# The expert layer without sorting in device memory: rows gathered and put back by 0/1 matrices on TensorE

## What was changed

1. **Nothing is sorted in device memory.** `N2R` now lies in `nT` and stays there. For each window VectorE builds a 0/1 matrix `SEL` (128 tokens x 32 rows, for four blocks of tokens) by comparing each token's two distances to the window's first row, `DPOS`, with 0 to 31. Window starts are rounded up to multiples of 32 for each expert, so one subtraction of 32 moves `DPOS` on. `gather()` on TensorE is 16 products of `SEL` with `N2R` into bank 1; ScalarE copies them (`GROW`), VectorE transposes 32x32 blocks (`XWT`) and adds the shift (`XW`). The gather for the next window stands between a window's hidden products and its w2 products.
2. **The hidden rows** are turned by VectorE's block transpose in place of TensorE's transpose and the copy; the order of the hidden units is arranged so that the moving columns of w1 and w3 are 128 neighbours (`w13[:, :, k, P * j:P * j + P]`) instead of every fourth.
3. **Nothing is put back through device memory.** `PLACE` (32 rows x 512 tokens, four copies of it on the four groups of 32 partitions) holds the weight where a token's position is the row. `scatter` multiplies `YO` by it: 8 products for a window, each with 32 rows (one group of partitions), 128 channels and 512 tokens. Chunks 0 to 5 of channels are summed over all windows in banks 2 to 7; for chunks 6 and 7 there is no bank left, so bank 1 takes each and VectorE adds it to `xT` within the window (`placed`, `add`). After the last window VectorE adds the six banks.
4. **Three buffer pairs for w1 and w3** (`ring`, `S0`, the freed `TAIL`) and two for w2. Eight matrices are loaded ahead in place of six. w1 and w3 of expert e follow the hidden products of e - 3; w2 of e - 1 follows the last product of e - 3.
5. `dve_tables` and the two sines on ScalarE run after half of the windows; five small loads move from ScalarE's queue to GpSimd's; `TURN_ORDER` begins with chunks 6 and 7; the first three loads of the next layer wait for windows instead of the gathered rows.

```diff
-CREDITED = ("h_mm", "ht_ready", "hts_ready", "yo_act", "y_part", "merged")
+CREDITED = ("h_mm", "y_part", "h2_ready", "merged")
-TURN_ORDER = (0, 7, 1, 2, 3, 4, 5, 6)
+ADDED = 2
+TURN_ORDER = (6, 7, 5, 0, 1, 2, 3, 4)
+        IOTA32, DPOS, RID, FOLDED = DT_[:, 0:WIN], DT_[:, 32:40], DT_[:, 40:41], DT_[:, 64:64 + WIN]
+        POSROW, WROW = S1[:, 4096:5120], S1[:, 5120:6144]
+        PLACE = S1[:, 6144:7168]
+        W2_AT = (ring[:, SLAB:2 * SLAB], S1[:, 0:SLAB])
+        PAIR_AT = ((ring[:, 0:SLAB], ring[:, 2 * SLAB:3 * SLAB]), (S0[:, 0:SLAB], S0[:, SLAB:2 * SLAB]),
+                   (TAIL[:, 0:SLAB], TAIL[:, SLAB:2 * SLAB]))
...
# SyncE
+            load(1, PAIR_AT[0][1], 1, "pair0_landed")
+            sp.wait_ge(S("mix2_ready"), KD)
+            load(0, PAIR_AT[1][0], 2, "pair1_landed")
+            slot_free(1)
+            load(0, PAIR_AT[0][0], 1, "pair0_landed")
+            slot_free(2)
+            load_pair(0, pair_of(0))
+            load_w2(0, 0)
+            load(1, PAIR_AT[1][1], 2, "pair1_landed")
+            sp.wait_ge(S("transposed"), AFTER["n2_turned"] + 8)
+            load_w2(1, 1)
             sp.wait_ge(S("vector_milestone"), AFTER["tab_ready"] + 1)
-                    sp.wait_ge(S("h_mm"), CREDIT + end)
-                    load(b, 0, e)
-                    load(b, 1, e)
-                    sp.wait_ge(S("y_part"), CREDIT + end)
-                    load(b, 2, e)
+            def next_loads(e, b, half):
+                end = table(sp, ROW_END, e - 3, 1, MAXW)
+                sp.wait_ge(S("h_mm"), CREDIT + end)
+                load_pair(e, b)
+                sp.wait_ge(S("y_part"), CREDIT + end)
+                load_w2(e - 1, half)
...
# GpSimd
-                    pool.indirect_dma_start(
-                        out=sorted_d, out_offset=bass.IndirectOffsetOnAxis(ap=POS[:, 4 * k + t:4 * k + t + 1], axis=0),
-                        in_=N2R[:, t, :], in_offset=None).then_inc(S("scattered"), 16)
-                    pool.dma_start(y_d[window(start, i), :].rearrange("r (t c) -> t r c", c=256), YO).then_inc(S("y_stored"), 16)
-                pool.indirect_dma_start(out=YG[:, n, :], out_offset=None, in_=y_d[0:NASG, :],
-                                        in_offset=bass.IndirectOffsetOnAxis(ap=POS[:, n:n + 1], axis=0)) \
...
# TensorE
+            def gather():
+                for t in range(NT):
+                    for q in range(4):
+                        m = mm(PS[WIN * q:WIN * q + WIN, 1, 0:256], SEL[:, t, :], N2R[:, t, 256 * q:256 * q + 256], t == 0, t == NT - 1)
+                m.then_inc(S("g_mm"), 1)
+            def scatter(bank, q, side, alone):
+                return pe.matmul(bank, YO[WIN * q:WIN * q + WIN, P * side:P * side + P], PLACE[WIN * q:WIN * q + WIN, 0:T],
+                                 start=alone, stop=alone, skip_group_check=True)
+            def spread(bank, columns):
+                for k in range(TOPK):
+                    for t in range(NT):
+                        m = mm(PS[:, bank + k, P * t:P * t + P], columns[:, k, t:t + 1].to_broadcast([P, P]), ident[:, :], True, True)
+                m.then_inc(S("transposed"), 1)
+            gather()
+            spread(4, POSF)
+            pe.wait_ge(S("vector_milestone"), AFTER["route_done"] + 1)
+            spread(6, WTS)
...
-                                       w13[:, :, k, j::4], k == 0, k == KD - 1)
+                                   w13[:, :, k, P * j:P * j + P], k == 0, k == KD - 1)
+                    pe.wait_ge(S("sel_ready"), w + 2)
+                    pe.wait_ge(S("place_ready"), w + 1)
+                    gather()
...
+                    pe.wait_ge(S("yo_act"), w + 1)
+                    pe.wait_ge(S("g_copied"), w + 2)
+                    for side in range(2):
+                        for q in range(3):
+                            scatter(PS[:, ACC + 2 * q + side, :], q, side, False)
+                        if side:
+                            pe.wait_ge(S("h2_ready"), CREDIT + ADDED * w + 1)
+                        scatter(PS[:, 1, :], 3, side, True).then_inc(S("placed"), 1)
...
# VectorE, one window
+                step.link(dve.tensor_tensor(v3(HR, WIN), HS.rearrange("p (c j) -> p j c", j=4),
+                                            PS[:, 0, P:2 * P].rearrange("p (c j) -> p j c", j=4), ALU.mult))
+                dve.transpose(HT.rearrange("p j r -> p (j r)"), HR).then_inc(S("ht_ready"), 1)
+                dve.wait_ge(S("g_copied"), w + 2)
+                rows(step.link)
+                step.link(dve.tensor_scalar(DPOS, DPOS, float(WIN), None, ALU.subtract))
+                select(step.link)
+                for side in range(ADDED):
+                    dve.wait_ge(S("placed"), ADDED * w + (side + 1))
+                    add(6 + side, 1).then_inc(S("h2_ready"), 1)
+                step.link(dve.tensor_scalar(RID, RID, float(WIN), None, ALU.add))
+                places(step.link)
...
+            link(dve.memset(PSF[:, 512 * ACC:512 * (ACC + 6)], 0.0))
+            for k in TURN_ORDER[ADDED:]:
+                add(k, ACC + k).then_inc(S("h2_ready"), 1)
...
# SyncE, first three loads of the next layer
+                        if L == 0:
+                            end = table(sp, ROW_END, NEXP - 3 + j // 2, 1, MAXW)
+                            sp.wait_ge(S("y_part" if j == 2 else "h_mm"), CREDIT + end)
```

More of the change, by code:

```diff
@@ L360, in table, with pair_of, both_matrices @@
+        PEELED, UNROLL = 4, 6
+        def pair_of(e):
+            return (e + 2) % 3
+        def both_matrices(b):
+            if b == 0:
+                return ring[:, :].rearrange("p (s k n) -> p s k n", s=3, n=FF)[:, 0::2]
+            return (S0[:, :] if b == 1 else TAIL[:, 0:2 * SLAB]).rearrange("p (s k n) -> p s k n", s=2, n=FF)
         def table(eng, row, e, lo, hi):
             return eng.value_load(TAB[0:1, bass.ds(NEXP * row + e, 1)], min_val=lo, max_val=hi)
-        def window(start, i):
-            return bass.ds(nc.s_assert_within(start + WIN * i, 0, NASG, skip_runtime_bounds_check_because="its rows are its expert's"), WIN)
@@ L390, in sp_moe @@
-            load(1, 1, 1)
-            sp.wait_ge(S("vector_milestone"), AFTER["tab_ready"] + 1)
-            sp.wait_ge(S("vector_milestone"), AFTER["route_done"] + 1)
-            with sp.Fori(1, NEXP // 2) as m:
-                for b in range(2):
-                    e = 2 * m + b
-                    end = table(sp, ROW_END, e - 2, 1, MAXW)
-                    sp.wait_ge(S("h_mm"), CREDIT + end)
-                    load(b, 0, e)
-                    load(b, 1, e)
-                    sp.wait_ge(S("y_part"), CREDIT + end)
-                    load(b, 2, e)
+            slot_free(0)
@@ L402, in sp_moe @@
+            for e in range(3, PEELED):
+                next_loads(e, pair_of(e), (e - 1) % 2)
+            with sp.Fori(0, (NEXP - PEELED) // UNROLL) as m:
+                for b in range(UNROLL):
+                    next_loads(UNROLL * m + (PEELED + b), pair_of(PEELED + b), (PEELED + b - 1) % 2)
+            end = table(sp, ROW_END, NEXP - 3, 1, MAXW)
+            sp.wait_ge(S("y_part"), CREDIT + end)
+            load_w2(NEXP - 1, (NEXP - 1) % 2)
             sp_second(sp)
@@ new lines, in dve_moe @@
+            dve.wait_ge(S("g_copied"), 1)
+            dve.wait_ge(S("shift_moved"), 32)
+            rows(link)
+            link(dve.tensor_scalar(DPOS, DPOS, float(WIN), None, ALU.subtract))
+            select(link)
+            dve.wait_ge(S("scalar_milestone"), AFTER["rows_copied"] + 2)
+            link(dve.memset(PSF[:, 512 * ACC:512 * (ACC + 6)], 0.0))
+            places(link)
+            with dve.Fori(0, HALFWAY) as w:
+                window(w)
+            dve_tables(dve)
+            total = windows(dve)
```

318 lines of the change are left out of this document (120 added, 198 removed).

## What the kernel has to compute

```python
# 512 tokens of 1024 channels, fp32; 64 experts, top 2 of one group; w1, w3: 1024x512, w2: 512x1024
n2 = rmsnorm(h) * (1 + sc2) + sh2
weights, e_glob = two experts for each token, and their weights     # 1024 assignments
for e in range(64):                                                 # the rows of expert e, any number
    hdn = silu(x[e] @ w1[e]) * (x[e] @ w3[e])
    y[e] = hdn @ w2[e]
moe[token] = sum over its two experts of weight * y
h = h + g2 * moe                                                    # then the entry norm of the next layer
```

## Where the time went without the edit

| what | us |
|---|---|
| three timed runs, median (ends) | 3091.76 (3089.01 to 3091.88) |
| the profiled execution: its span, first to last instruction | 3092.5 |
| of it up to the end of routing (positions ready) | 888.6 |
| from there to the first product of the first window | 36.7 |
| 65 windows, first product to last (925.32 to 1891.93) | 966.6 |
| from there to the first product of the next layer (1919.45) | 27.5 |
| two attention layers to the end | 1173.1 |

### One profiled run, no edit

How to read it: one execution, slowest core, us unless ns; L and a number is a source line. 1 busy time by engine, 2 the same in 40 slices (tenths; PEclk the granted TensorE clock), 3 DMA queues, 4 the chain that set the end, 5 groups by cost and what they waited for, 6 DMA issues and landing times.

```text
span 3092.5 us, 42087 instructions
## 1 busy us (share of the span) xinstructions
PE 2606.2 (84%) x15133; PEld 1583.0 (51%) x15134; DVE 1268.4 (41%) x2259; ACT 720.8 (23%) x1358; POOL 697.2 (23%) x707
## 2 busy tenths in 40 slices
PE   7998999999957666666666665999989999998998
PEld 3445444777842222222222222667558877655687
DVE  3557599437550000000000003772474548245544
ACT  3118012003131111111111111222453113144420
POOL 1006011225420000000000002321065461203642
PEclk9999999999979988888888887999999999999999
DMA  8346222133347999999999997132002223200030
GB/s 235 112 156 241 82 82 82 55 137 136 140 169 330 424 424 425 425 425 425 425 424 424 424 425 295 56 124 82 1 2 82 82 84 124 82 28 1 10 128 28
DMA packets 131093, 605.49 MB, mean 196 GB/s; under 512 B 16436, under 2 KB 35476, under 8 KB 105380
## 3 DMA queue, kind: packets, MB, share of 16 engines
q1 hardware_dynamic: 115872, 581.58, 47.3%
q0 software_dynamic: 12192, 17.53, 2.3%
q10 hardware_dynamic: 2916, 4.85, 0.4%
HBM read 588.73 MB, written 15.11 MB: 195 GB/s over the span
## 4 chain that ended last, share of the span: by engine, by line
PE 64%; DMA 24%; DVE 8%; issue 1%; ACT 1%; SPq 1%; POOL 0%; DVEq 0%; ACTq 0%; POOLq 0%
PE PS L2200 31%; PE PS L1946 23%; DMA S<-in_w 22%; PE PS L1009 7%; PE PS L1257 1%; DMA ring<-in_w_ada 1%; DVE TAIL L1685 1%; DVE RSTD L1641 1%; DVE TAIL L752 1%; SPq L376 0%; DVE S L1728 0%; DVE tri L2798 0%; DVE PS L1824 0%; PE PS L496 0%; DMA ring<-decay_rows 0%
## 5 line engine op out<-in xcount | busy, mean ns | idle before, releaser
L2200 PE MATMUL PS<-nT,ring 128*128 128x512 f32 x1248 | 548.5, 597 | 7.3 <-ACT nT L2573 2.7
L2200 PE MATMUL PS<-ring,S 128*32 128x256 f32 (+3 forms) x3400 | 337.6, 540 | 166.6 <-DMA ring<-in_w 136.3
L2200 PE MATMUL PS<-S 128*32 128x256 f32 (+3 forms) x3328 | 357.6, 548 | 137.9 <-DMA S<-in_w 117.2
L2200 PEld LDWEIGHTS PS<-nT,ring 128*128 128x128 f32 x1248 | 235.2, 191 | 293.2 <-issue 281.8
L2200 PEld LDWEIGHTS PS<-ring,S 128*32 128x32 f32 (+1 forms) x3400 | 143.5, 128 | 339.1 <-issue 312.7
L694 DVE TENSOR_TENSOR S<-S,PS 128x128 f32<-128x128 f32 x65 | 18.7, 288 | 710.4 <-ACT S L586 710.4
L2200 PEld LDWEIGHTS PS<-S 128*32 128x32 f32 (+1 forms) x3328 | 134.9, 133 | 312.1 <-issue 265.5
L435 POOL DMA_DIRECT2D expert_rows<-S x65 | 44.9, 690 | 948.9 <-ACT S L589 873.8
L2914 DVE SCALAR_TENSOR_TENSOR S<-S,COL 128x512 f32<-128x512 f32 x240 | 171.0, 785 | 0.0
L1946 PE MATMUL PS<-S 128*128 128x256 f32 x712 | 165.1, 379 | 0.0
L1946 PE MATMUL PS<-S,ring 128*128 128x256 f32 x696 | 164.6, 381 | 0.5 <-ACT PAIR L1993 0.5
(11 more groups left out here) (471 smaller groups left out, 3804.1 us busy)
## 6 DMA issues: line engine op xcount, KB each, us to landing
ring<-in_w SPq DMA_DIRECT2D x96, 2048.0 KB, 21.8
S<-in_w SPq DMA_DIRECT2D x96, 2048.0 KB, 21.8
ring<-in_w_in SPq DMA_DIRECT2D x40, 2048.0 KB, 7.8
ring<-in_w_ada SPq DMA_DIRECT2D x12, 2048.0 KB, 10.1
TAIL<-decay_rows SPq DMA_DIRECT2D x20, 640.0 KB, 5.4
expert_rows<-S POOLq DMA_DIRECT2D x65, 128.0 KB, 10.4
ring<-in_w_ssm_out SPq DMA_DIRECT2D x4, 2048.0 KB, 8.2
ring<-in_cmp_w SPq DMA_DIRECT2D x4, 2048.0 KB, 8.3
```

What stands on the lines that cost most here:

```text
L2200: return pe.matmul(o, l, r, start=start, stop=stop)
```

## Expected

The prediction took the DMA stream of expert weights at about 424 GB/s as the bound. Gains of 27.1 (start), 28.8 (stream) and 16.0 (tail) made 71.9 us, giving 3020 us in a range from 3002 to 3058.

## Timing with the edit

The edit saved 1.7% of the run time.

The changed kernel takes 3045.11 us, the median of four runs (3039.36 to 3047.06), against 3091.82 us before (3089.01 to 3092.00, four runs): a ratio of 0.983 with a 95% interval of 0.981 to 0.985. That is 46.7 us less; forecast were 72 less, at 3020 in a range from 3002 to 3058. The profiled execution took 3043.51 us, its span is 3041.4. The gain is there and in the three places forecast, but one microsecond in six of it is missing up to the anchor, and some more behind it.

The account below looks back on a forecast made before the run.

Parts of the forecast that it names:

- the three places forecast: Gains up to the end of the additions to `xT`: first refill 27.1 us, weight stream 28.8, tail 16.0.
- the anchor: The end of the additions to `xT` after the expert loop, at 1922.2 us before, forecast at 1850.3.
- The start: Ahead of the expert stream: first refill of a weight buffer issued at 916.7 us instead of 943.78, gain 27.1.
- Stores and matrices: Expert stream: 184 matrices left instead of 186, 4.94 us each instead of 5.04 without the stores; gain 28.8 us.
- The rival that the queue gains nothing: Expert stream: the weights' queue gains nothing from the missing stores, 18 us missing, 3038 us; chance 0.10.
- Contiguous reads: Hidden products: with neighbouring columns of w1 and w3, 64 passes take 3.8 us instead of 7.45.
- Row groups overlap: Scatter: products on the four groups of 32 partitions run together, 2.9 us a window.
- TensorE becomes the bound: Scatter: if row groups run one after the other, a window takes 16.0 us and the kernel 3120; chance 0.11.
- The cover is 2.9 us wide: Expert loop: TensorE needs 11.9 us a window against the stream's 14.8, leaving 2.9 us.
- I cost it at nothing: Sine tables half way through the windows: one window up to 16 us late, caught up by TensorE, no cost.
- of some other kind: Loop branches, or instructions fetched while the DMA engines are full, leave a gap; about 3060 us, chance 0.07.
- The clock rival: TensorE's products: half clock after waits adds 3 us a window, up to 10 in all, 3030 us; chance 0.17.

Follow-up runs that it names:

- e6: Changed kernel with the first refill held until the end of the second window's scatter; 946.7 us from first refill to the end of the additions to `xT`.
- e5: Changed kernel with a 128 KB store to device memory added back for each of 64 windows; 969.6 us from first refill to the end of the additions.
- e3: Changed kernel with the loop over experts 4 to 63 written out and the sine tables cut in four pieces; 3036.13 us, ratio 0.979 to the kernel before.
- e8: Changed kernel with the hidden products again reading every fourth column of w1 and w3; 3185.46 us.
- e7: Changed kernel without six of the eight scatter products of a window; 942.3 us from first refill to the end of the additions.
- e4: Changed kernel with each transfer of an expert's matrix bringing only a quarter of its columns; a turn of six experts took 80.4 us.
- e1: Changed kernel with the loop over experts 4 to 63 written out (UNROLL 60 in place of 6); 3036.54 us, ratio 0.981 to the kernel before.
- e11: Changed kernel with TensorE reading the next expert's two table entries before its wait for the copy to `YO`; 3036.35 us, ratio 0.980 to the kernel before.
- e9: The changed kernel run again without an edit, beside the kernel before on another chip; 3045.01 us, ratio 0.982.

## Review

### Why the prediction was right and where it was off

- **The start was right.** 917.0 for 916.7. In it some steps were off both ways: clearing took 2.6, not 3.3, the spreads 2.5 and 2.0, not 3.4 each, the gather ahead of w2 3.3, not 1.9 (half clock). e6 shows that it counts one to one.
- **Stores and matrices: right.** e5 gives 19 to 24 us for the stores' part, forecast 18. The rival that the queue gains nothing is out; from 940 to 1000 us the bytes stood at 426 to 427, and in e3 the weights ran at the 424 GB/s of the forecast.
- **Contiguous reads: right**, 3.66 for 3.8, and e8 gives the price of the contrary.
- **Row groups overlap: right**, 16 passes of 512 columns in 3.13 (forecast 2.9). That TensorE becomes the bound by the scatter is out; e7 says that twelve of its sixteen passes are free.
- **"The cover is 2.9 us wide" failed.** This is the step. The window, 11.7, was right, and the turn was not: 12.0 us more at each jump (2.0 a window) and 1.7 us in 23 of the other 52 windows (0.6) bring it to 14.3; by e4 it is 14.4. The reserve was some 0.4 us, so what else comes up, the tables above all, isn't caught up soon. e1, e3 and e11 make the cover good again, each in its own way, and get 6.5, 6.7 and 5.2 of the missing 11.5 us (against e9 11.6, 11.8 and 10.3 of 16.6).
- **"I cost it at nothing" (the sine tables)** holds only with that cover. The turn with the tables took 98.1 us instead of 89.5, the next 87.0: some 6 us lost in a kernel without reserve. In e1 and e3 the difference is 0.2.
- **What I named as a gap "of some other kind"**, loop branches and instructions fetched while the DMA engines are full, at 0.07, was there, at 6.5 to 11.6 us (e1) where I had put 40. The DMA queues from 1000 to 1836 us (packets, MB, share of 16 engines), of the changed kernel:

```profile
DMA packets 24307, 352.23 MB, mean 421 GB/s; under 512 B 2680, under 2 KB 2680, under 8 KB 2828
q1 hardware_dynamic: 24220, 350.80, 99.2%
q8 instruction: 87, 1.43, 0.7%
```

  Before, the 372.48 MB of the earlier trace rows are the weights' 364.78 and the other queue's 7.69, and no instructions among them:

```profile
q0 software_dynamic: 8352, 7.69, 2.6%
```

  A turn of TensorE has some 1700 passes and weight loads, two passes to a product (8016 and 8016 in those 836 us, 56 windows); the body before had two experts. The Trainium skill (Runtime: NRT & Kernel Launch, Instruction fetch mechanics) says that a jump to a place no longer held makes the sequencer fetch it first, and that kernels are better written out. The trace agrees, and the written-out loop of e1 shows that it is not the bytes:

```profile
q8 instruction: 66, 1.08, 0.5%
```

  There too instructions come all the time, 1.08 MB against 1.43 with nine jumps, but the longest stop of TensorE at an issue is 0.9 us. No view ties a packet of this queue to TensorE's stop; that the stop is this fetch is inferred from its going with the jump (e1) and shrinking from 9.3 to 4.9 us with idle DMA engines (e4). I should have counted the instructions of a body of six.
- **The clock rival** was right in kind (hidden products at 5.35) and wrong in cause. I tied it to waits for transfers and wrote that without them the clock has no cause to fall; in the changed kernel it came behind a 1 us gap at the table entries. Not each such gap did it: 28 of the 51 were followed by fast products, and what sets them apart no run tells.
- **Left open, 4.8 us.** Even e3 needs 938.4 where I had 933.6, with its engines full. 1.5 of it is the first 5 us at 301 GB/s. The rest, about 3, may be my 4.5 us of latency; no run tells. Those 4.5 were a remainder that hangs on rounding: 185 x 5.04 is 932.4 and not 932.8, and with 877.6/174 it is 933.1, so 4.2 to 4.9.
- **Behind the anchor, 8.9 us.** Nothing there is changed, and the kernels whose code is the same from there on needed 1161.3 (e7), 1161.5 (e1), 1170.4, 1171.6, 1172.9, 1172.9, 1173.3, 1174.7, 1176.5, 1178.0, 1178.0, 1179.1 us; before 1170.3, changed 1179.3. It is a scatter of 18 us that no part of the change orders. In its place in the chain it is products at the lower clock: 58 of them took 19.6 us from 2661.7 on, and 59 took 14.7 us in the layer before. I had priced this stretch without a range; it alone can move the result by 0.3% either way.
- **The range was wide.** 3045 lies in it, but under none of its named cases: 7 us over the stream's 3038 and 15 under the 3060 of the other gaps. And its lower end, 3002, is 5 us under what its two terms give (3020 less 5.7 and 7.3).

### What to carry to other kernels

Sum a loop's chain over a whole turn, not over one pass of its body: the jump back of a long body, with its code fetched anew, was 12 us here and took two thirds of the cover. A reserve against stops is spent only once; before costing two stops at nothing, subtract the first. And a small wait ahead of the longest products can be dearer than its length, if the clock falls in it: moving two table reads by a few lines did as much as writing out sixty experts.

### What the runs showed that I had not expected

- Behind a gap of 0.9 to 1.1 us ahead of the hidden products the granted clock fell to 0.50 in 23 windows of 51 (26 of 49 in e9), behind one of 0.68 to 0.87 us (e1, e3) in none of 120, and with none ahead (e11) it was low in 1 of 50, behind a wait of 5.0 us for w2.
- A jump back over some 1700 passes and weight loads stops TensorE for 4.9 us in the mean with the DMA engines mostly idle and for 9.3 with full ones; straight through the same code, with 1.08 MB of instructions fetched on the way, it doesn't stop.
- Hidden products with a step of four take 7.49 us at clock 1.00; with neighbouring columns 3.66 at 1.00 and 5.35 when it falls under them.
- e3's weights ran at 424.2 GB/s (354.60 MB in 836 us) for 0.836 ms with the engines' share at 1.00: the run that moved the most bytes in that time.
